# A gather stage rewritten from loops over passes of U rows and V rows into an unrolled order of U and V pairs

## What was changed

The loops over passes go. All 512 slots are unrolled, and GpSimd issues for each slot its U row and right after it its V row, into a ring of 12 slots with room for both (24 rows in place of 16). It reads the indices from where they were chosen; the copies to a small tile are gone. Slots are worked on in groups of four: four dot products, one gelu on four columns, one product with four gates, three diagonals (in a ring of 8) for TensorE, one row added on VectorE. A third of the choice for the next tile is placed behind the dot products of three groups in four, so a head is chosen in four groups. The small gatekeeper copies and the copy of the scores in the choice are gone, and so are the products with zero that opened and closed PSUM accumulation; each tile now has PSUM banks of its own. The final norm of a tile is done during the groups of the next, with two of its buffers put into a tile that is free by then.

```diff
+ROWS = 12
+GROUP = 4
+DIAGS = 8
+ADDED = 3
+
+
+def added_before(n):
+
+    return n // GROUP if ADDED is not None and n % GROUP <= ADDED else -(-n // GROUP) if ADDED is not None else 0
...
-        ring = sb("row_ring", [P, RING, D])
-        now = sb("idx_now", [P, RING], U32)
-        dots = sb("dots_now", [P, RING])
-        dot = sb("dots", [P, TT, SLOTS])
-        coef = sb("coef", [P, TT, SLOTS])
-        diag = sb("diag", [P, RING, P])
-        zero = sb("zero", [P, P])
+        ring = sb("row_ring", [P, ROWS, 2, D])
+        dots = sb("dots", [P, NS])
+        coef = sb("coef", [P, NS])
+        diag = sb("diag", [P, DIAGS, P])
         sums = sb("gate_sum", [P, PH])
-        gatekeeper = sb("gatekeeper", [P, 1], U32)
-        gain = sb("norm_f_gain", [P, D])
-        junk = sb("norm_f_squares", [P, D])
+        gain, junk = chip.hT[:, 0:2, :].rearrange("p k s -> p (k s)"), chip.hT[:, 2:4, :].rearrange("p k s -> p (k s)")
         st = sb("norm_f_stats", [P, 4, TT])
...
+                    for n in range(NS):
+                        t, s, r = n // SLOTS, n % SLOTS, n % ROWS
+                        if s % TOPK == 0 and (t or s // TOPK == PH - 1):
+                            pool.wait_ge(picked, t * PH + s // TOPK - (PH - 2))
+                        at = bass.IndirectOffsetOnAxis(ap=idx[:, t, s:s + 1], axis=0)
+                        if n >= ROWS:
+                            pool.wait_ge(dotted, n - ROWS + 1)
+                        pool.indirect_dma_start(ring[:, r, 0, :], None, A["peer_u"], at).then_inc(u_row[r], 16)
+                        if n >= ROWS:
+                            if (n - ROWS) % GROUP == ADDED:
+                                pool.wait_ge(v_added, added_before(n - ROWS) + 1)
+                            else:
+                                pool.wait_ge(v_multiplied, multiplied_before(n - ROWS) + 1)
+                        pool.indirect_dma_start(ring[:, r, 1, :], None, A["peer_v"], at).then_inc(v_row[r], 16)
...
+                    done = Steps(dve, v_step)
+
+                    def dot(n):
+                        r = n % ROWS
+                        dve.wait_ge(u_row[r], 16 * (n // ROWS + 1))
+                        dve.tensor_tensor_reduce(ring[:, r, 0, :], ring[:, r, 0, :], h2[:, n // SLOTS, :], 1.0, 0.0,
+                                                 ALU.mult, ALU.add, dots[:, n:n + 1]).then_inc(dotted, 1)
+
+                    def add_row(n):
+                        r, t = n % ROWS, n // SLOTS
+                        dve.wait_ge(v_row[r], 16 * (n // ROWS + 1))
+                        if added_before(n):
+                            dve.wait_ge(v_added, added_before(n))
+                        dve.scalar_tensor_tensor(out=chip.x[:, t, :], in0=ring[:, r, 1, :], scalar=coef[:, n:n + 1],
+                                                 in1=chip.x[:, t, :], op0=ALU.mult, op1=ALU.add).then_inc(v_added, 1)
...
+                    def weigh(G):
+                        t, s = G * GROUP // SLOTS, G * GROUP % SLOTS
+                        c = coef[:, G * GROUP:(G + 1) * GROUP]
+                        dve.wait_ge(gelu_done, G + 1)
+                        dve.tensor_tensor(c, c, gate[:, t, s:s + GROUP], ALU.mult).then_inc(coef_ready, 1)
...
+                    for G in range(NS // GROUP):
+                        t, part = G * GROUP // SLOTS, G % (SLOTS // GROUP)
+                        if part == 0:
+                            gates(t)
+                        for n in range(G * GROUP, (G + 1) * GROUP):
+                            dot(n)
+                        h, piece = divmod(part, TOPK // GROUP)
+                        if t + 1 < TT:
+                            if piece == 0:
+                                choice.sides(done, t + 1, h)
+                            elif piece == 1:
+                                choice.pairs(done)
+                            elif piece == 2:
+                                choice.names(done, t + 1, h, picked)
+                        if t and part == 4:
                             take(t - 1)
-                        if t >= 2:
-                            mean(t - 2)
-                        with dve.Fori(0, TURNS) as i:
-                            n = 2 * t + 1
-                            add_row(n, t, i, 0)
-                            if t + 1 < TT:
-                                done = Steps(dve, v_step, i * Choice.STEPS + steps)
-                                choice.sides(done, t + 1, i)
-                                add_row(n, t, i, 1)
-                                choice.pairs(done, t + 1, i)
-                                add_row(n, t, i, 2)
-                                choice.names(done, t + 1, i, picked)
-                            else:
-                                add_row(n, t, i, 1)
-                                add_row(n, t, i, 2)
-                            add_row(n, t, i, 3)
-                            dve.wait_ge(v_added, i * len(ADDED) + (t * TURNS + 1) * len(ADDED))
-                        if t + 1 < TT:
-                            steps += PH * Choice.STEPS
-                        if t >= 3:
-                            steps += norm(t - 3)
+                        if t and part == 8:
+                            mean(t - 1)
+                        if t and part == 12:
+                            norm(t - 1)
+                        weigh(G)
+                        if ADDED is not None:
+                            dve.wait_ge(coef_ready, G + 1)
+                            add_row(G * GROUP + ADDED)
...
+                    for G in range(NS // GROUP):
+                        t, part = G * GROUP // SLOTS, G % (SLOTS // GROUP)
+                        if part == 0:
                             act.wait_ge(picked, PH * t + 1)
                             act.activation(gate[:, t, :], gate[:, t, :], ACT.Exp).then_inc(exped, 1)
...
+                        if t and part == 6:
+                            square(t - 1)
+                        if t and part == 10:
+                            root(t - 1)
+                        at = slice(G * GROUP, (G + 1) * GROUP)
+                        act.wait_ge(dotted, at.stop)
+                        act.activation(coef[:, at], dots[:, at], ACT.Gelu).then_inc(gelu_done, 1)
+                        act.wait_ge(coef_ready, G + 1)
+                        for n in range(at.start, at.stop):
+                            if n % GROUP == ADDED:
+                                continue
+                            m = multiplied_before(n)
+                            if m >= DIAGS:
+                                act.wait_ge(v_multiplied, m - DIAGS + 1)
+                            act.activation(diag[:, m % DIAGS, :], chip.ident[:], ACT.Copy,
+                                           scale=coef[:, n:n + 1]).then_inc(diag_ready, 1)
...
                 def _(pe):
...
+                    for n in range(NS):
+                        if n % GROUP == ADDED:
+                            continue
+                        t, s, r, m = n // SLOTS, n % SLOTS, n % ROWS, multiplied_before(n)
+                        ends = s == SLOTS - 1 - (ADDED == GROUP - 1)
+                        pe.wait_ge(v_row[r], 16 * (n // ROWS + 1))
+                        pe.wait_ge(diag_ready, m + 1)
                         for b2 in range(2):
...
+                            last = pe.matmul(chip.ps[:, 2 * t + b2, :], diag[:, m % DIAGS, :],
+                                             ring[:, r, 1, b2 * 512:(b2 + 1) * 512], start=s == 0, stop=ends)
+                        last.then_inc(v_multiplied, 1)
```

More of the change, by code:

```diff
@@ L1289, in top16 @@
         done.wait()
-        self.let_through()
         for j in range(n):
@@ L1304, in sides, with pairs @@
     def sides(self, done, t, h):
[L1306 to L1311, removed]
+        mine = self.scores[:, t, h * 2 * NKEYS:(h + 1) * 2 * NKEYS].rearrange("p (a n) -> p a n", n=NKEYS)
+        self.top16(done, mine, self.left, 2, self.top, self.topi)
+    def pairs(self, done):
         dve = self.dve
@@ L1323, in names @@
         dve = self.dve
-        done(dve.tensor_scalar(self.gate[:, t, bass.ds(h * TOPK, TOPK)], self.best[:, 0, :], self.best[:, 0, 0:1], None,
+        done(dve.tensor_scalar(self.gate[:, t, h * TOPK:(h + 1) * TOPK], self.best[:, 0, :], self.best[:, 0, 0:1], None,
                                ALU.subtract))
@@ L1439, in _ @@
                     dve.wait_ge(iota_ready, 1)
+                    done = Steps(dve, v_step)
                     for h in range(PH - 1):
                         dve.wait_ge(s_out, 2 * h + 2)
-                        done = Steps(dve, v_step, h * Choice.STEPS)
                         choice.sides(done, 0, h)
-                        choice.pairs(done, 0, h)
+                        choice.pairs(done)
                         choice.names(done, 0, h, picked)
                     dve.wait_ge(picked, PH - 1)
-PASSES = tuple((kind, t) for t in range(TT) for kind in "uv")
@@ L1450 @@
```

(157 more changed lines are left out.)

18 lines of the change are left out of this document (3 added, 15 removed).

## The program it belongs to

```python
def peer_ffn(h, wq, keys, u_tab, v_tab):
    B, S, D = h.shape
    hb = h.reshape(-1, PEER_BLOCK, D)

    def block_fn(xb):
        T = xb.shape[0]
        q = (xb @ wq).reshape(T, PEER_HEADS, 2, PEER_KHALF)
        s = jnp.einsum('thpc,hpnc->thpn', q.astype(jnp.float32), keys.astype(jnp.float32))
        v1, i1 = lax.top_k(s[:, :, 0], PEER_TOPK)
        v2, i2 = lax.top_k(s[:, :, 1], PEER_TOPK)
        cand = (v1[..., :, None] + v2[..., None, :]).reshape(T, PEER_HEADS, PEER_TOPK * PEER_TOPK)
        cidx = (i1[..., :, None] * N_KEYS + i2[..., None, :]).reshape(T, PEER_HEADS, PEER_TOPK * PEER_TOPK)
        sc, pos = lax.top_k(cand, PEER_TOPK)
        idx = jnp.take_along_axis(cidx, pos, axis=-1)
        gate = jax.nn.softmax(sc, axis=-1)
        ug = jnp.take(u_tab, idx, axis=0)
        act = jax.nn.gelu(jnp.einsum('td,thkd->thk', xb, ug).astype(jnp.float32), approximate=False)
        vg = jnp.take(v_tab, idx, axis=0)
        return jnp.einsum('thk,thkd->td', (gate * act).astype(xb.dtype), vg)

    return lax.map(block_fn, hb).reshape(B, S, D)
```

## Baseline

| | |
|---|---|
| device time, median of three | 4214.49 us (4205.32 to 4226.21) |
| span of the profiled execution | 4219.5 us |
| PE busy | 2899.0 us (69%) |
| DVE busy | 2273.1 us (54%) |
| ACT busy | 934.2 us (22%) |
| POOL busy | 1497.4 us (35%) |
| queue of the gathers | 147456 packets, 536.94 MB, 35.1% of 16 engines' span |
| share of time before, in and after the stage | 0 to 980, 980 to 2597, 2597 to 4219.5 us |

### Profiler output for the unedited kernel

How to read it: one execution, slowest core, us unless ns; L and a number is a source line. 1 busy time by engine, 2 the same in 40 slices (tenths; PEclk the granted TensorE clock), 3 DMA queues, 4 the chain that set the end, 5 groups by cost and what they waited for, 6 DMA issues and landing times. The chain is left out here.

```text
span 4219.5 us, 39309 instructions
## 1 busy us (share of the span) xinstructions
PE 2899.0 (69%) x12736; PEld 2132.4 (51%) x12736; DVE 2273.1 (54%) x4460; ACT 934.2 (22%) x1606; POOL 1497.4 (35%) x1454
## 2 busy tenths in 40 slices
PE   7689799782049206900970198797799979857998
PEld 6389799671023102300330034655687877546876
DVE  4655554457766776677667623254455322365543
ACT  3322122130012001100210022242333222344332
POOL 0322021036887888788778873000000000000000
PEclk9899799786579658955995599886899989568999
DMA  3200000126899989989998896200222312002222
GB/s 118 104 16 1 23 9 1 60 95 210 299 329 364 327 311 353 359 311 323 363 359 310 317 369 228 78 1 26 88 96 83 91 65 62 30 25 95 99 75 89
DMA packets 188256, 692.29 MB, mean 164 GB/s; under 512 B 21168, under 2 KB 21424, under 8 KB 182256
## 3 DMA queue, kind: packets, MB, share of 16 engines
q0 software_dynamic: 147456, 536.94, 35.1%
q1 hardware_dynamic: 40688, 153.85, 10.7%
HBM read 681.24 MB, written 9.47 MB: 164 GB/s over the span
## 5 line engine op out<-in xcount | busy, mean ns | idle before, releaser
L1701 PE MATMUL ps<-row_ring,diag 128*128 128x512 f32 x1536 | 693.8, 605 | 900.5 <-ACT diag L1660 871.1
L1701 PEld LDWEIGHTS ps<-row_ring,diag 128*128 128x128 f32 x1536 | 284.2, 192 | 1310.5 <-ACT diag L1660 906.0
L1536 DVE CUSTOM_DVE_ANT_0 row_ring<-row_ring,h 128x1024 f32<-128x1024 f32 x512 | 627.3, 1227 | 221.1 <-DMA row_ring<-in_peer_u_dram,idx_now 211.2
L1515 POOL DMA_INDIRECT row_ring<-in_peer_u_dram,idx_now x512 | 625.5, 1222 | 146.0 <-issue 136.9
L1202 POOL TENSOR_TENSOR x_res<-x_res,post_normed 128x1024 f32<-128x1024 f32 x8 | 18.6, 2346 | 1612.6 <-DVE post_normed L1189 1612.6
L1515 POOL DMA_INDIRECT row_ring<-in_peer_v_dram,idx_now x512 | 526.5, 1028 | 145.7 <-issue 135.6
L1547 DVE SCALAR_TENSOR_TENSOR x_res<-row_ring,coef,x_res 128x1024 f32<-128x1024 f32 x128 | 164.7, 1287 | 327.5 <-DMA row_ring<-in_peer_v_dram,idx_now 327.5
L164 PE MATMUL ps<-h_parts,up_parts 128*128 128x512 f32 x704 | 276.1, 392 | 15.3 <-DVE up_parts L176 15.3
L165 PE MATMUL ps<-h_parts,up_parts 128*128 128x512 f32 x704 | 275.4, 391 | 0.0
L166 PE MATMUL ps<-h_parts,up_parts 128*128 128x512 f32 x704 | 275.3, 391 | 0.0
L1660 ACT ACTIVATE diag<-ident,coef 128x128 f32<-128x128 f32 x384 | 149.4, 400 | 501.9 <-PE ps L1701 496.3
(11 more groups left out here) (468 smaller groups left out, 5758.4 us busy)
## 6 DMA issues: line engine op xcount, KB each, us to landing
up_ring<-in_ffn_w_up_dram SPq DMA_DIRECT2D x44, 1024.0 KB, 4.8
row_ring<-in_ffn_w_down_dram SPq DMA_DIRECT2D x44, 512.0 KB, 3.5
w_ring<-in_w_in_dram SPq DMA_DIRECT2D x20, 512.0 KB, 3.5
w_ring<-in_peer_wq_dram SPq DMA_DIRECT2D x16, 512.0 KB, 3.5
row_ring<-in_peer_u_dram,idx_now POOLq DMA_INDIRECT x512, 6.0
row_ring<-in_peer_v_dram,idx_now POOLq DMA_INDIRECT x512, 6.2
w_ring<-in_od_w_qk_dram SPq DMA_DIRECT2D x16, 512.0 KB, 3.6
fed<-rwkv_scratch SPq DMA_DIRECT2D x8, 768.0 KB, 4.9
```

The source lines that it names most:

```text
L1515: pool.indirect_dma_start(ring[:, s, :], None, A["peer_u"] if kind == "u" else A["peer_v"], bass.IndirectOffsetOnAxis(ap=now[:, s:s + 1], ...
L1536: dve.tensor_tensor_reduce(ring[:, s, :], ring[:, s, :], h2[:, t, :], 1.0, 0.0, ALU.mult, ALU.add, dots[:, s:s + 1]).then_inc(u_used, 1)
L1701: last = pe.matmul(chip.ps[:, bank + b2, :], diag[:, s, :], ring[:, s, b2 * 512:(b2 + 1) * 512], start=False, stop=False, skip_group_check ...
```

## A guess before measuring

With the index copies gone, DMA was to bound the gather stage: 1479 us plus 20 for start and drain and 5 for tile seams, 1504 in place of 1617, 113 less; kernel 4101 us, range 4060 to 4155.

## On the chip

The edit saved 1.5% of the run time.

The changed kernel takes 4149.2 us (median of four, 4136.81 to 4161.98), 0.985 of the time before (95% interval 0.9814 to 0.9887). That is some 63 us less (65 by the two medians); 113 were forecast. The profiled execution went from 4219.5 to 4160.3 us. Measured from the first gather to the DMA that loads the next stage's first weights, the gather stage fell from 1616.3 us (980.9 to 2597.2) to 1554.6 (979.1 to 2533.7), and what lies ahead of it and behind it came out within 5 us of before. So nearly the whole change is in this stage.

The account below looks back on a forecast made before the run.

Parts of the forecast that it names:

- GpSimd's own work bounds the stage, and VectorE slows it: Gather stage, 980 to 2597 us: POOL's own work makes 1591 of 1617 us; U rows cost 1222 ns, V rows 1028.
- The copies take 147 us of GpSimd and are saved: Gather stage: index copies are 147 us of POOL's busy time (1299 less 1152), which the change drops.
- GpSimd then needs 1444 us, as the gathers' 1152 us stay as they are: Gather stage without index copies: POOL needs 1152 us of issuing plus 292 us of gaps, 1444 us.
- Mixing U and V spreads the dot products, so that neither side has a slow phase: Gather stage: mixing U and V rows spreads the dot products, leaving neither POOL nor DMA a slow phase; no separate size.
- The DMA engines cap the stage at 363 GB/s, 1479 us: Gather stage after the change: DMA becomes the limit, 1024 rows or 537 MB at the V pass's 363 GB/s, 1479 us.
- The other engines fit: Gather stage, per eight rows: DMA needs 11.6 us, DVE only 8.2 us, so other engines keep up.
- the feared chain of handovers: Group's dots, gelu, product, diagonals, matmuls wait on each other: 13.2 us a group, stage 1690, kernel 4287; slower had 0.05.

## Review

### Why the time fell by little more than half of what was forecast

The stage is paced by GpSimd, which issues the 1024 gathers one after another with gaps of 0.30 us and no other pause, and the change did two things to it. It dropped the index copies, which helps, and it issues U and V rows in turn, which harms: more gathers then begin well before the end of a long VectorE instruction and are held off until it is over (415 took over 1.0 us, and 356 in the old order without copies). The clearest measure of each: the old order of passes with only the copies gone took 4080.96 us, 0.9694 of the kernel before (0.966 to 0.9729). The changed kernel with the copies put back took 4246.62 us, 1.0082 (1.006 to 1.0105). So the new order, with its groups of four and its alternating gathers, is slower than the old one both with the copies and without; the gain of 1.5% that was measured is the copies' gain less the cost of the order. It is the turns of U and V that cost, not the groups: with four U rows and then four V rows, and all else as in the changed kernel, it took 3965.27 us.

Point by point:

- *GpSimd's own work bounds the stage, and VectorE slows it.* Right. With VectorE's dot products and added rows cut to 64 columns, a gather took 946 ns in place of 1194, the time from the first gather to the end of the last (the stretch) fell from 1535 to 1314 us, and the kernel took 3951.87 us, timed once. With the gathers cut to half the bytes and VectorE left as it was, the stretch was 1618 us and not shorter.
- *The copies take 147 us of GpSimd and are saved.* Right in the old order, where the stretch fell from 1601 to 1455 us without them, by 146. In the new order they were worth 81 us.
- *GpSimd then needs 1444 us, as the gathers' 1152 us stay as they are.* This step failed. In the changed kernel the gathers took 1223 us, 71 more, and GpSimd needed 1535. (The other 20 us are gaps: the sum had 292, and 1024 gathers left 312.) The sum of the forecast kept the mean length of a gather through a change that moved every dot product against every gather.
- *Mixing U and V spreads the dot products, so that neither side has a slow phase.* This was the wrong reading behind it. With U and V in turn, a U row lands about every 3 us (1535 us over 512), and its dot product starts on landing, in the way of the gather that is about to start or has just done so: 330 of 512 dot products waited for their row. 251 of 512 V gathers took 0.99 us or more; in the old order without copies it was 120. The proof is a run in which GpSimd issued four U rows and then four V rows, with all else as in the changed kernel: only 168 gathers took over 1.0 us, gathers fell to 1031 us in sum, the stretch to 1343 us, and the kernel took 3965.27 us, 0.9402 of before (0.9375 to 0.9429). The alternation of the gathers is therefore worth some 184 us against the changed kernel.
- *The DMA engines cap the stage at 363 GB/s, 1479 us.* This failed too. A share of 0.97 had been read as full. With short VectorE work the same gathers moved 408 GB/s at a share of 1.03, so the cap is near 1314 us (with half the bytes as well, the stretch was 1285). In the old order without copies the stretch was already 1455, under the supposed cap. The real sign was the time to landing: 6.2 us in the changed kernel, 6.6 with the gathers in fours at a share of 1.02, and 16.6 when the engines were full. The Trainium skill, page "Perfetto Trace Analysis", section "Roofline", states that a single active core may exceed its 358 GB/s share of memory bandwidth and is bounded by its 16 DMA engines at about 435 GB/s; the 408 here agrees with it.
- *The other engines fit.* Right: in the changed kernel GpSimd never had a gap longer than 0.35 us, so it never waited for room in the ring, and the feared chain of handovers, at 13.2 us a group, didn't come up; a group took 12.0 us (1535 over 128), at GpSimd's pace. TensorE's matmuls on V rows grew from a mean of 605 to 753 ns, with a mean granted clock of 0.78 in the stage, between the two levels of 1.2 and 2.4 GHz, where the V pass had 0.97, nearly all of it at 2.4, at no cost, as it was waiting anyway (651 us of idle time before these matmuls).

The forecast of 113 us was thus put together from a DMA cap that doesn't bind and a GpSimd time that left out 91 us (1535 less 1444). The two errors went opposite ways: the cap stood 35 us above the forecast's own figure for GpSimd (1479 against 1444) and so made up for part of the 91. That 4149.2 us still lies in the range of 4060 to 4155 is in part luck.

What stays open is how long VectorE and GpSimd keep in step. That meeting times matter is shown: the same 640 long VectorE instructions lengthened the gathers, over 0.94 us each, by 345 us with half the bytes, 260 in the changed kernel, 177 in the old order without copies and 69 with gathers in fours. That the back-to-back rhythm (a gather every 1.25 us, a dot product every 1.28) is what lets gathers through in fours is read from the timeline, where 379 gathers began in the last 0.15 us of a long VectorE instruction and only 118 in the changed kernel; it wasn't tested apart from the order of the gathers. Nor was the unrolling of the other engines.

### What to carry to other kernels

Where GpSimd issues gathers beside VectorE instructions of a microsecond, ask of every change to the order which gathers will start while such an instruction runs, as their length isn't a constant; work in batches on both sides (several gathers whose rows are used back to back) can beat an even mix by far. Before taking a DMA share near 1 for the limit, look at the time to landing and at whether the issuing engine ever waits for room (a gap longer than its usual one): if it never does, the issuing engine is the limit. A change of several parts is best judged with each part alone, as a gain can hide a larger loss.

### What the runs showed of the hardware

A gather that a 1024-column float32 VectorE instruction with two inputs holds off ends 0.79 to 0.83 us after that instruction (415 gathers of the changed kernel), and one that begins outside such an instruction takes 0.94 us (0.95 where it moves 256 KB in place of 512); with gaps of 0.30 us, 1024 of them took 1285 us, a floor of 1.25 us each. Gathers that began in the last 0.06 to 0.12 us of such an instruction weren't lengthened by it or by the next (0.95 us at most with the gathers in fours). Fewer bytes made the stage slower: with half as many, rows landed in 3.7 us instead of 6.2 and V gathers went from 1203 to 1360 ns. And the DMA share of a window is no linear measure of fullness: 0.95 went with 347 GB/s, 1.03 with 408. At 1.02 and 400 GB/s rows still landed in 6.6 us; at 1.03 it was 16.6.
